# Six weight slots and an earlier request of four blocks in the last pass of a streaming encoder layer

### Which function is being tuned?

```python
u = rms_norm(x, g_pre_mix) * (1 + sc1) + sh1
z, xbc, dt_raw, p, gates = jnp.split(u @ w_in, [...], axis=-1)
xs, bm, cm = split(silu(causal_dwconv(conv_hist, xbc)))
y, h_final = ssd_chunked(xs, dt, a, bm, cm, h0)
y_ssd = (rms_norm_by_group(y * silu(z)) * g_ssd_norm) @ w_ssd_out
y_pool = einsum(multiscale_pool(pool_hist, p), w_pool_group) * pool_scale
mix = (sigmoid(g_a) * y_ssd + sigmoid(g_b) * y_pool) @ w_o
x = x + gt1 * rms_norm(mix, g_post_mix)
v = rms_norm(x, g_pre_mlp) * (1 + sc2) + sh2
x = x + gt2 * rms_norm(square(relu(v @ w_up)) @ w_down, g_post_mlp)
```

### What does the change do?

Two more slots are added for the 28 blocks of the last step. They lie in chunk rows 2 and 3 of `xs_all` and `zs_all`, of which the sample uses only row 0. Block k of the last step goes to slot (k + 4) mod 6, so the first two go to the new slots; these wait for the last prompt tile's so and wo products instead of an earlier block. In the queue, the first four blocks of the last step move from its beginning to the end of the step before, ahead of the state stores and their waits.

```diff
-    wslot = ring(NWSLOT, [128, 4096], BF16, "wsl")
+    wslot = [w[:] for w in ring(NWSLOT, [128, 4096], BF16, "wsl")]
...
+    for rows in (xs_all, zs_all):
+        wslot.append(rows[:].rearrange("p a b -> p (a b)")[:, 2 * DI:4 * DI])
...
+    n_last = len(wseq) - 28 if do_sample and n_ptiles else len(wseq)
+    slot_of = [n % NWSLOT if n < n_last else (n - n_last + 4) % 6 for n in range(len(wseq))]
+    prev_of = [max([m for m in range(max(0, n - 12), n) if slot_of[m] == slot_of[n]], default=None) for n in range(len(wseq))]
...
     def slot_free(q, n):
 
-        if n >= NWSLOT:
-            key = wseq[n - NWSLOT][2]
+        m = prev_of[n]
+        if m is not None:
+            key = wseq[m][2]
             q.wait_ge(S[key[0]], at(*key))
-            if n - NWSLOT in n_kp:
-                q.wait_ge(S[f"ws{n % NWSLOT}"], n_kp[n - NWSLOT])
+            if m in n_kp:
+                q.wait_ge(S[f"ws{slot_of[n]}"], n_kp[m])
+        elif n >= NWSLOT:
+            q.wait_ge(S["so"], at("so", n_ptiles - 1, 7))
+            q.wait_ge(S["wo"], at("wo", n_ptiles - 1, NSUB - 1, 1))
...
         for t, t1, t2 in steps():
             if t is not None:
-                w_next(4)
+                if t.s == 0:
+                    w_next(4)
                 x_upto("r", t, 0)
...
                 w_next(2)
                 x_upto("f", t, t.lj)
                 w_next(2)
+            if t1 is not None and t1.s == 1:
+                w_next(4)
             if t1 is not None and t1.last:
                 T = t1.ti
```

More of the change, by code:

```diff
@@ L288, in build_once @@
     for n, (nm, b, _) in enumerate(wseq):
-        k_ = n % NWSLOT
+        k_ = slot_of[n]
         if nm != "so" and (nm, b) not in seen_:
@@ L300, in slot_free @@
     def slot_free(q, n):
-        if n >= NWSLOT:
-            key = wseq[n - NWSLOT][2]
+        m = prev_of[n]
+        if m is not None:
+            key = wseq[m][2]
             q.wait_ge(S[key[0]], at(*key))
-            if n - NWSLOT in n_kp:
-                q.wait_ge(S[f"ws{n % NWSLOT}"], n_kp[n - NWSLOT])
+            if m in n_kp:
[3 more added lines that the diff above has]
+            q.wait_ge(S["wo"], at("wo", n_ptiles - 1, NSUB - 1, 1))
     def wview(n, ncol):
-        return wslot[n % NWSLOT][:].rearrange("p (a b) -> p a b", b=ncol)
+        return wslot[slot_of[n]].rearrange("p (a b) -> p a b", b=ncol)
     def fill(t):
@@ L379, in weights @@
             if n in IN:
-                pe.wait_ge(S[f"wi{n % NWSLOT}"], n_in[n])
+                pe.wait_ge(S[f"wi{slot_of[n]}"], n_in[n])
             else:
-                pe.wait_ge(S[f"wl{n % NWSLOT}"], n_ld[n])
+                pe.wait_ge(S[f"wl{slot_of[n]}"], n_ld[n])
             return wview(n, ncol)
@@ L1315, in cast_in @@
             slot_free(pool, n)
-            e.dma_start(out=wslot[n % NWSLOT][:], in_=w_f32[nm][b]).then_inc(S[f"wi{n % NWSLOT}"], 16)
+            e.dma_start(out=wslot[slot_of[n]], in_=w_f32[nm][b]).then_inc(S[f"wi{slot_of[n]}"], 16)
         e.memset(ones_f[:], 1.0).then_inc(S["pi"], mark("pi", "ones"))
@@ L1477, in w_next @@
                     m = KEPT[(nm, b)]
-                    sp.wait_ge(S[f"ws{m % NWSLOT}"], n_kp[m])
+                    sp.wait_ge(S[f"ws{slot_of[m]}"], n_kp[m])
                 slot_free(sp, i)
-                e.dma_start(out=wslot[i % NWSLOT][:], in_=w_bf[nm][b][:, 0:4096]).then_inc(S[f"wl{i % NWSLOT}"], 16)
+                e.dma_start(out=wslot[slot_of[i]], in_=w_bf[nm][b][:, 0:4096]).then_inc(S[f"wl{slot_of[i]}"], 16)
         def keep_block(n):
             nm, b, _ = wseq[n]
-            sp.wait_ge(S[f"wi{n % NWSLOT}"], n_in[n])
-            e.dma_start(out=w_bf[nm][b][:, 0:4096], in_=wslot[n % NWSLOT][:]).then_inc(S[f"ws{n % NWSLOT}"], 16)
+            sp.wait_ge(S[f"wi{slot_of[n]}"], n_in[n])
+            e.dma_start(out=w_bf[nm][b][:, 0:4096], in_=wslot[slot_of[n]]).then_inc(S[f"ws{slot_of[n]}"], 16)
         def store(n):
```

### What does the profiler show before the change?

The page is one execution under the profiler, slowest core; times in us unless marked ns, Lnnn a source line. Parts: engine busy times, 40 slices in busy tenths (PEclk is TensorE's granted clock), DMA queues, the critical chain, the costliest instruction groups (busy, mean ns, idle before and its releaser), DMA issues.

```text
span 3197.8 us, 58877 instructions; the slowest of 8 cores (3174.5 to 3197.8 us)
## 1 busy us (share of the span) xinstructions
PE 2780.2 (87%) x16995; PEld 1415.0 (44%) x17294; DVE 1752.4 (55%) x3953; ACT 1575.8 (49%) x4272; POOL 1175.5 (37%) x1613
## 2 busy tenths in 40 slices
PE   3764789999999999999999999999999999987953
PEld 2342344554455445544455345544554445533431
DVE  4555357742875377644874386536774386425221
ACT  2453336752676346653675266633665266524321
POOL 1044430655045511554054513562155504551220
PEclk9965799999999999999999999999999999998976
DMA  9977666985533544335533553354433534266566
GB/s 182 220 165 202 182 212 171 220 223 191 185 131 130 192 149 154 137 127 190 180 118 132 197 171 127 128 175 160 167 132 131 192 132 135 98 239 224 189 212 244
DMA packets 89352, 547.36 MB, mean 171 GB/s; under 512 B 10992, under 2 KB 11248, under 8 KB 35392
## 3 DMA queue, kind: packets, MB, share of 16 engines
q1 hardware_dynamic: 81952, 492.66, 44.5%
q0 software_dynamic: 7088, 50.92, 10.2%
HBM read 514.42 MB, written 80.57 MB: 186 GB/s over the span
## 4 chain that ended last, share of the span: by engine, by line
PE 64%; DMA 13%; DVE 8%; issue 7%; ACT 6%; POOL 1%; SPq 0%; DVEq 0%; ACTq 0%; POOLq 0%
PE psf L403 41%; PE psf L550 14%; DMA yp<-s_xb 2%; DMA s_wsl<-wb_gat 2%; ACT s_junk L676 2%; PE psf L599 2%; PE psf L601 2%; DMA s_wsl<-wb_so 1%; ACT s_E L891 1%; PE psf L497 1%; DMA s_wsl<-w_z 1%; DMA s_wsl<-w_xbc 1%; DMA wb_xbc<-s_wsl 1%; DMA s_wsl<-w_ada 1%; PE psf L622 1%
## 5 line engine op out<-in xcount | busy, mean ns | idle before, releaser
L403 PE MATMUL psf<-s_uT,s_wsl 128*128 128x512 bf16 (+1 forms) x3950 | 818.8, 362 | 95.5 <-DMA s_wsl<-wb_gat 32.1
L403 PEld LDWEIGHTS psf<-s_uT,s_wsl 128*128 128x128 bf16 x4032 | 367.0, 100 | 530.2 <-issue 137.3
L550 PE MATMUL psf<-s_wsl,s_HD 128*128 128x512 bf16 (+1 forms) x2037 | 487.3, 381 | 17.4 <-DMA s_wsl<-wb_dn 12.6
L403 PE MATMUL psf<-s_VT,s_wsl 128*128 128x512 bf16 (+1 forms) x2227 | 474.7, 355 | 17.4 <-DMA s_wsl<-wb_up 9.4
L891 ACT ACTIVATE s_E<-psf,s_da 128x128 f32<-128x128 f32 (+1 forms) x1056 | 298.5, 365 | 268.6 <-PE psf L601 267.5
L1432 POOL TENSOR_TENSOR s_zs_all<-s_ybf,s_zs_all 128x256 bf16<-128x256 bf16 (+1 forms) x264 | 184.7, 699 | 608.9 <-DVE s_ybf L1221 608.8
L1413 POOL TENSOR_TENSOR s_xg<-s_xs_all,s_wts 128x256 bf16<-128x256 bf16 (+1 forms) x264 | 166.5, 631 | 655.3 <-DVE s_wts L1189 654.9
L1202 DVE TENSOR_TENSOR s_Mg<-s_E,psf 128x512 bf16<-128x512 f32 (+1 forms) x264 | 177.0, 671 | 333.1 <-ACT s_E L891 332.8
L754 ACT ACTIVATE s_HD<-psf,s_colp 128x512 f32<-128x512 f32 (+1 forms) x288 | 207.3, 734 | 218.2 <-PE psf L403 191.7
L550 PEld LDWEIGHTS psf<-s_wsl,s_HD 128*128 128x128 bf16 (+1 forms) x2112 | 199.9, 98 | 217.8 <-issue 20.0
L403 PEld LDWEIGHTS psf<-s_VT,s_wsl 128*128 128x128 bf16 x2304 | 200.8, 98 | 207.1 <-issue 13.9
(11 more groups left out here) (164 smaller groups left out, 4182.8 us busy)
## 6 DMA issues: line engine op xcount, KB each, us to landing
s_wsl<-wb_xbc SPq DMA_DIRECT2D x64, 1024.0 KB, 6.2
s_wsl<-wb_up SPq DMA_DIRECT2D x64, 1024.0 KB, 5.9
s_wsl<-wb_dn SPq DMA_DIRECT2D x64, 1024.0 KB, 5.3
s_wsl<-wb_so SPq DMA_DIRECT2D x36, 1024.0 KB, 7.6
s_xb<-xp SPq DMA_DIRECT2D x64, 512.0 KB, 4.5
s_wsl<-wb_z SPq DMA_DIRECT2D x32, 1024.0 KB, 5.7
s_wsl<-wb_gat SPq DMA_DIRECT2D x32, 1024.0 KB, 7.5
x_scr<-s_xb SPq DMA_DIRECT2D x32, 512.0 KB, 7.5
```

What stands on the lines that cost most here:

```text
L403: inst = e.matmul(out, lhsT=l, rhs=r, start=(i == 0), stop=(i == n - 1))
L550: inst = e.matmul(bank[j][0:nt, 0:512], lhsT=HD_[:, fc, o:o + nt], rhs=state["W"][:, kk, :], start=(fc == 0), stop=(fc == 31))
```

### What were the times without the change?

| | us |
|---|---|
| median of 3 runs (3197.88 to 3478.06) | 3200.41 |
| profiled execution, its own time | 3198.86 |
| its span, slowest core | 3197.8 |
| spans of the eight cores | 3174.5 to 3197.8 |
| TensorE matmul busy | 2780.2 (87%) |
| DMA share of the chain of work that ended last | 13% |

### Faster or slower?

About level: a run takes 0.3% less time than it did.

| | us |
|---|---|
| median of 9 runs of the changed kernel (3189.27 to 3603.98) | 3194.72 |
| ratio to the kernel before, 95% interval | 0.997 (0.9958 to 0.9982) |
| that is, of 3200 us | 9.6 us less (5.8 to 13.4) |
| profiled execution, its own time | 3192.26 |
| its span, slowest core (core 0) | 3191.2 |

The kernel is faster by 0.3%, about half of the 19.5 us that were forecast, and its median lies just above the forecast range of 3171 to 3194 us. Four of the nine runs were disturbed (one or both dies at a lower clock), which the ratio leaves out; the median of the other five is 3190.57 us, inside that range.

A forecast was written before the change was run, and what follows sets the result against it. In the last pass, block arrival behind one in-order SyncE queue was taken to set the pace, TensorE mostly idle. Terms 3.5 + 7 + 4 + 5 = 19.5 us (0.6%) less gave 3181 us, between 3171 and 3194.

The forecast's parts named there:

- The head: Start of the last step: the row tile store before block 5, freed of four loads, takes about 4 us, not 7.4; gain 3.5 us.
- The slots up to W_o: Blocks 5 to 10 requested together, about 2.7 us each; last W_o block lands near 3110 or 3111; 7 us from slots.
- The up blocks behind W_o: Up-projection blocks 1 to 6 are loaded before needed, so the last is asked for about 4 us earlier relative to TensorE.
- The norm between W_o and the up product: The norm behind the last W_o block was to keep its length: no gain or loss.
- The second stop of the queue: The store that took 12.9 us, before the down blocks, starts earlier and beside two loads instead of four: 5 us.
- The tail: The eight down blocks already run close to the DMA rate, so the last 29 us (3168.6 to 3197.8) stay.
- The rival named in the forecast: More loads in flight lengthen both awaited stores; doubling costs 20 us, minus 7 us, about 3213 us; no chance of its own.

### Why the forecast gain was twice too large: the DMA engines had no time left for the extra slots

The forecast was 19.5 us less in four terms; measured were 9.6 us (0.3%). The main cause: the extra slots were to bring the W_o product 7 us forward, and on the profiled core of the kernel before (the slowest, core 6) the DMA engines were already busy for 88 to 100% of the time in which it waited, so that slots had next to nothing to fill. In each profile four of the eight cores end the last prompt MLP some 15 us later than the others and set the time; on those four the last step became 9.0 us shorter. Term by term, as medians of those four, with positions counted from the end of that MLP:

1. The head. The four blocks requested early were to free the DMA engines for the store of a prompt row tile that the in-order SyncE queue waits for: 3.5 us. Right, and somewhat larger: the sample's row, which is loaded behind that wait, was asked for 5.0 us earlier (at 9.6 instead of 14.6 us). The store fell from 7.4 to 2.65 us in the two profiled cores, and it also began 1.1 us sooner.

2. The slots up to W_o: 7 us were forecast, by taking the wait for a slot as what held the next loads back. This is the step that failed, and the main cause of the small gain. W_o started only 3.4 us earlier, so 1.5 of the 5.0 us from the head were lost on the way instead of 7 gained. The forecast took 370 to 400 GB/s, the busiest slices of the last 300 us, for eight blocks in a row. In fact the DMA engines of the profiled core were already busy for 88 to 100% of that stretch with four slots, at 261, 334 and 388 GB/s in thirds; with six it was 82 to 100% at 263, 331 and 363 GB/s. The last W_o block was asked for 6 us earlier, counted from the sample's row, and took 16.9 us instead of 10.6. Three runs show that bytes over rate, and not slots, set W_o: with 4 MB less to load and the same requests it started 8.9 us earlier; with six slots but at most four requests in flight it started only 1.4 us later; with six slots and the request of the first four blocks left at its old place it started 2.5 us later than before the change. Where the 1.5 us went is less clear: with the up blocks, the first of the sample's MLP, held back until the last W_o block had landed, W_o started 1 to 2 us earlier than in the changed kernel, so their prefetch can account for it; but with four slots and only the request moved, the stretch from the sample's row to W_o was as long (33.3 us by the medians) as with six (33.1).

Why the rate is not 400 is read from two cores of a pair (0 and 1, 2 and 3, and so on) in the changed kernel, the earlier one (core 1) first, then the later one (core 0), in the same windows (the last three numbers are the granted clock, the DMA share and GB/s):

```profile
3081.00:3088.00 7.00, 2.55 (x83) 2.45 (x84) 0.85 (x5) 1.07 (x9) 4.07 (x19) 0.50 1.02 425
...
3102.00:3109.00 7.00, 3.08 (x9) 0.91 (x7) 0.75 (x2) 3.05 (x7) 0.00 (x0) 0.74 0.98 332
```

```profile
3081.00:3088.00 7.00, 2.57 (x77) 2.37 (x78) 6.44 (x10) 1.82 (x10) 4.50 (x6) 0.58 0.19 76
...
3102.00:3109.00 7.00, 2.19 (x75) 2.06 (x72) 1.17 (x6) 0.84 (x5) 2.10 (x10) 0.50 1.01 335
```

While core 0 moves 76 GB/s, core 1 gets 425 GB/s; once both load, they get 335 and 332, with DMA shares of 1.01 and 0.98. The same holds for the other three pairs (417 to 420 GB/s beside 138 to 208 in the first window, 324 to 337 on all six cores in the second). The Trainium skill, HBM Reference, section "Specifications (TRN2)", says that the two cores of a pair share one memory, that a core alone reaches about 425 GB/s and that each gets about 358 when both stream. The trace agrees on the first number; for the second it shows less, 320 to 349 GB/s on all eight cores from 3095 to 3109 us, and in the 7 us before that, at shares of 1.02 and 1.03, up to 385 beside 344. No run here let only one core of a pair load, so that the neighbour is the cause rests on the traces, not on an experiment. The 9.4 MB that must pass between the sample's row and W_o (eight blocks of 1.05 MB, two loads of half of that) need 28.6 us at 330 GB/s, an estimate. The profiled core took 33.1 us at 320 GB/s on average, so about 10.6 MB passed, by the same estimate 1.2 MB of them for what is used behind W_o.

3. The up blocks behind W_o: 4 us forecast. Right: from the start of the up product, the first of the sample's MLP, to the request of the second prompt row store it took 2.6 us instead of 6.3. The slots did this: it took 2.5 us with six slots and the old request, 5.2 us with four slots and the early one. The norm between W_o and the up product was to keep its length; that step became 0.8 us longer (18.2 to 19.0 us).

4. The second stop of the queue, at that row store: 5 us forecast, since the store would stand beside two loads and not four. From its request to the down product it took 19.9 us instead of 21.1: 1.2 us. The row store fell from 12.9 to 10.2 us in the profiled cores, not to 8. In those 10.2 us the core moved 253 GB/s at a DMA share of 0.75 and its neighbour 402 GB/s at 1.01; whether the neighbour slowed it is not shown. With that store asked for right behind the W_o blocks the kernel was 4.8 us (medians) to 5.8 us (ratios) faster than the changed kernel on the same chip, and the stop still lasted 7.6 us, because a 64 KB store that needed 1.95 us before then waited behind two 1 MB loads. The forecast had priced the stop as a store of half a megabyte; 7.6 of the 13.1 us of the unmoved case stay without that store.

5. The tail: forecast unchanged; from the down product to the last store it took 26.6 us instead of 27.9. Right within a microsecond or so.

The rival named in the forecast, that more loads in flight lengthen both stores and make the kernel slower, did not happen: both stores became shorter. The direction was right and so was the place, the last step; the second and the fourth term were oversized by 8.5 and 4 us.

### What carries over to other kernels?

Before you give a weight ring more slots, read the DMA share in the stretch in which TensorE waits for blocks, not over the whole span: here, at 0.82 to 1.01, two more slots brought 1.4 us of 7, while fewer bytes brought 8.9 and an earlier start of the stretch 3.4. Take the rate for the estimate from a window in which the neighbouring cores load too. In an in-order queue, price a wait for a completion with all the loads requested just ahead of it, and look for what an earlier request is put in front of: here state stores that another engine waited for.

### What did the runs show of the hardware?

- In the changed kernel one core of a pair moved 404 to 425 GB/s in the 14 us in which its neighbour moved only 4 to 208, and each core 320 to 349 GB/s, at the same DMA share of 0.98 to 1.03, in the 14 us in which all eight loaded.
- The time of a small store depends on what stands ahead of it in the queue: 64 KB took 1.95 us once the loads ahead had landed and 7.6 us right behind two loads of 1 MB; 60 KB took 8.55 us behind a load and a store of 1 MB; 512 KB took 2.65 us with nothing asked for in the 12 us before it and 12.9 us behind up blocks. The Trainium skill, DMA: Bandwidth & Descriptors, section "Queues, rings and completion order", says that descriptors on one DMA engine are consumed in ring order, and that completion is nevertheless not strictly first in, first out. These times fit the first part; no run here shows the second.
